# Encoder layer on one core: an order of its own for every engine after the last w_in product, and the first head's columns copied in SBUF

## The chip, the cores and the metric

The kernel runs on one core of a Trainium2 chip. The metric is the time of one execution in device microseconds, the median of the runs; less is better. A profiled execution is a run of its own, with its own time.

## The reference

One encoder layer is computed for two sequences, 256 and 1024 tokens of width 1024, in float32. Everything after the attention is untouched by the change.

```python
u = _layer_norm(x) * (1 + sc1) + sh1
h = u @ w_in
q_a, k_a, v_a, q_lat, kv_lat, k_rope = jnp.split(h, offs, axis=-1)
q_a = _apply_rope(_rms_norm(q_a.reshape(B, S, GQA_HEADS, GQA_HEAD_DIM), gqa_q_norm), *rope_a)
k_a = _apply_rope(_rms_norm(k_a.reshape(B, S, GQA_KV_HEADS, GQA_HEAD_DIM), gqa_k_norm), *rope_a)
o_a = _block_attention(q_a, k_a, v_a, GQA_HEAD_DIM ** -0.5)
q_m = (_rms_norm(q_lat, mla_q_norm) @ w_uq).reshape(B, S, MLA_HEADS, MLA_NOPE_DIM + MLA_ROPE_DIM)
kv = (_rms_norm(kv_lat, mla_kv_norm) @ w_ukv).reshape(B, S, MLA_HEADS, MLA_NOPE_DIM + MLA_V_DIM)
o_m = _block_attention(q_m, k_m, v_m, (MLA_NOPE_DIM + MLA_ROPE_DIM) ** -0.5)
mix = jnp.concatenate([_rms_norm(o_a, grp_norm_a), _rms_norm(o_m, grp_norm_b)], axis=-1) @ w_out
```

The attention has 8 grouped heads (2 key/value heads) and then 8 latent heads (MLA).

## The kernel before

The 1280 tokens are ten tiles of 128 (numbers 0 to 9, `NT` = 10). Every float32 product is three float32r products of a high and a low half (`three`, L209 to 214), so each operand is split: ScalarE makes the high half, VectorE or GpSimd the low one.

`projections` runs the tiles through a pipeline of turns, `for n in TURNS`, with `TURNS` = 15: in turn n the kernel normalises tile n, multiplies tile n - 1 by w_in, makes sums and norms for tile n - 2, and transposes and multiplies by w_uq and w_ukv tiles n - 3 and n - 4. Every engine has a block of its own with this loop (SP L433, TensorE L486, ScalarE L567, GpSimd L692, VectorE L744), and each runs its instructions in the order in which that loop writes them; semaphores do the rest. The last w_in product is in turn 10, so turns 11 to 14 are a tail in which each turn has only a few steps left.

The transposed results go to DRAM by stores on SP's queue (L455): per tile va (2 stores), grouped q, k and rotary k (6), MLA q and kn (4), vm (2). Tile 9's six grouped stores leave from GpSimd's queue (L730). `mla_tr` (L364) names the buffers of the MLA results; the last tile has its own, in the tiles of x.

`attention` begins with head 0. Its q and k lie in slot 0 of a ring of three slots (`head_slots`), each q_a, q_b, k_a, k_b of 128 x 1280. `load_first_heads` (L173) brings heads 0 and 1 from DRAM on SP, `set_ones` (L187) sets the rows and columns of ones on GpSimd, which also loads head 0's values (L741). Slot 0 lies at fixed addresses over w_in and w_uq of the first stage, so its loads wait for products with both.

Attention starts with `maxima` (L1188): approximate scores of head 0, of which VectorE takes the row maxima (L1353) and TensorE a transpose (L1219). ScalarE's queue then puts the row of maxima into q_b (L1323), after `k.all_read`, which waits for all reads of the projections' buffers:

```python
eng.wait_ge(t_ready, len(order))
eng.wait_ge(kv_ready, 2 * NT)
for done in (vm_lo, qm_roped, qk_ready, lat_ready, lath_ready):
    eng.wait_ge(done, NT)
```

Only then come the exact `scores` (L1137; L1156, L1157), the exponentials on ScalarE (L1289, L1293), their low halves on VectorE (L1345) and `values` on TensorE. GpSimd loads head 2 and all later ones (L1041), after `k.all_stored`, all stores of the projections.

## Time and profile before

| | |
|---|---|
| median of 3 runs | 1755.82 us (1753.86 to 1757.39) |
| profiled execution, own time | 1759.77 us |
| its span | 1757.8 us |
| TensorE busy | 1631.2 us, 93% of the span |
| VectorE, ScalarE, GpSimd busy | 67%, 48%, 31% |
| mean granted TensorE clock | 0.965 of full speed |

Times in the trace count from the span's start. The projections fill about the first 295 us, the attention goes to about 770 us, the rest is the output projection and the feed-forward part. TensorE's granted clock has two levels, 2.4 GHz (1.0) and 1.2 GHz (0.5).

### The profile page before, as it was taken

Reading aid. Unit: us, or ns where it says so; the run is one execution under the profiler, and the core shown is the slowest. Engines: PE = TensorE matmul, PEld = TensorE weight load, DVE = VectorE, ACT = ScalarE, POOL = GpSimd, SP = SyncE. Lnnn points to the kernel's source line nnn. Section 1 sums busy time; section 2 is a strip of 40 time slices with the busy share of each in tenths; the row PEclk is TensorE's granted clock in tenths of the full one; section 3 lists DMA queues with packets and bytes.
Section 4 is the critical chain, followed back from the end, with each engine's and each line's share of the span. In section 5 each row is a group of like instructions: output and inputs, shape, how many; then the busy total and the mean of one; then the engine's idle time right before and its main releaser. Section 6 shows DMA issues by size and latency. Waiting matters only on the chain.

```text
span 1757.8 us, 24129 instructions
## 1 busy us (share of the span) xinstructions
PE 1631.2 (93%) x8925; PEld 1394.1 (79%) x8925; DVE 1171.4 (67%) x1579; ACT 844.7 (48%) x1443; POOL 537.1 (31%) x541
## 2 busy tenths in 40 slices
PE   4899965899999999998986999999999999999998
PEld 2898863566666777777766999999999999788886
DVE  3888885687877787648886455445544555655698
ACT  3566643576766766775535333333333334444430
POOL 1133333210212222001242555555555654031000
PEclk8999987899999999999997999999999999999999
DMA  9234448563554545144343443454444446955752
GB/s 363 76 106 122 118 135 211 149 201 116 164 122 113 126 119 122 38 138 154 108 155 121 156 133 123 128 156 156 137 125 137 156 151 225 334 175 175 234 181 102
DMA packets 174949, 266.37 MB, mean 152 GB/s; under 512 B 20568, under 2 KB 117592, under 8 KB 171248
## 3 DMA queue, kind: packets, MB, share of 16 engines
q1 hardware_dynamic: 152476, 172.31, 30.7%
q0 software_dynamic: 20016, 75.71, 14.9%
q10 hardware_dynamic: 2340, 16.80, 3.0%
q8 instruction: 72, 1.18, 0.3%
q14 instruction: 45, 0.37, 0.1%
HBM read 177.82 MB, written 86.87 MB: 151 GB/s over the span
## 4 chain that ended last, share of the span: by engine, by line
PE 67%; issue 10%; DVE 9%; ACT 5%; POOL 4%; DMA 3%; SPq 2%; ACTq 0%; POOLq 0%; DVEq 0%
PE pair L212 18%; PE pair L213 18%; PE pair L214 18%; PE pair L1213 3%; PE pair L1159 2%; PE pair L1160 2%; PE pair L1161 2%; DVE max_col L1353 2%; PE pair L1156 1%; PE pair L1157 1%; POOL qm_tr L723 1%; ACT p_f L1289 1%; DMA w_ada_first<-in_w_ada 1%; PE pair L1240 1%; PE pair L1613 1%
## 5 line engine op out<-in xcount | busy, mean ns | idle before, releaser
L212 PE MATMUL pair<-x_s_hi,gate_up_hi 128*128 128x384 f32 (+1 forms) x704 | 217.8, 309 | 4.5 <-issue 4.5
L214 PE MATMUL pair<-x_s_hi,gate_up_lo 128*128 128x384 f32 (+1 forms) x704 | 217.7, 309 | 0.0
L213 PE MATMUL pair<-x_s_lo,gate_up_hi 128*128 128x384 f32 (+1 forms) x704 | 217.6, 309 | 0.0
L1289 ACT ACTIVATE p_f<-pair 128x1024 f32<-128x1024 f32 (+1 forms) x144 | 140.7, 977 | 138.4 <-PE pair L1157 67.4
L1345 DVE TENSOR_TENSOR p_lo<-p_f,p_hi 128x1024 fp32r<-128x1024 f32 (+1 forms) x144 | 167.2, 1162 | 42.8 <-ACT p_hi L1293 42.4
L1353 DVE TENSOR_REDUCE max_col<-pair 128x1 f32<-128x1024 f32 x128 | 155.7, 1221 | 53.7 <-PE pair L1213 53.7
L1877 DVE TENSOR_TENSOR gate_up_lo<-gate_up_raw,gate_up_hi 128x512 fp32r<-128x512 f32 x86 | 99.9, 1165 | 82.5 <-ACT gate_up_hi L1869 82.3
L212 PE MATMUL pair<-down_hi,hidden_hi 128*128 128x512 f32 x385 | 150.0, 390 | 2.2 <-ACT sum_f L2501 1.7
L214 PE MATMUL pair<-down_hi,hidden_lo 128*128 128x512 f32 x385 | 149.8, 389 | 0.0
L213 PE MATMUL pair<-down_lo,hidden_hi 128*128 128x512 f32 x385 | 149.8, 389 | 0.0
L1293 ACT ACTIVATE p_hi<-p_f 128x1024 fp32r<-128x1024 f32 (+1 forms) x144 | 145.8, 1013 | 4.6
L212 PEld LDWEIGHTS pair<-x_s_hi,gate_up_hi 128*128 128x128 f32 x704 | 133.4, 189 | 5.0 <-issue 5.0
L213 PEld LDWEIGHTS pair<-x_s_lo,gate_up_hi 128*128 128x128 f32 x704 | 133.6, 190 | 0.0
L214 PEld LDWEIGHTS pair<-x_s_hi,gate_up_lo 128*128 128x128 f32 x704 | 133.5, 190 | 0.0
L212 PE MATMUL pair<-x_even_hi,gate_up_hi 128*128 128x384 f32 (+1 forms) x352 | 110.3, 313 | 4.0 <-POOL gate_up_lo L1877 4.0
L212 PE MATMUL pair<-p_hi,v_hi 128*65 128x512 f32 (+1 forms) x288 | 112.0, 389 | 2.1 <-DVE p_lo L1345 1.3
L214 PE MATMUL pair<-x_even_hi,gate_up_lo 128*128 128x384 f32 (+1 forms) x352 | 110.2, 313 | 0.0
L213 PE MATMUL pair<-x_even_lo,gate_up_hi 128*128 128x384 f32 (+1 forms) x352 | 110.1, 313 | 0.0
L213 PE MATMUL pair<-p_lo,v_hi 128*65 128x512 f32 (+1 forms) x288 | 109.9, 382 | 0.0
L214 PE MATMUL pair<-p_hi,v_lo 128*65 128x512 f32 (+1 forms) x288 | 109.9, 382 | 0.0
L1213 PE MATMUL pair<-k_a,q_a 128*128 128x512 f32 (+3 forms) x288 | 93.5, 409 | 17.0 <-DMA k_a<-ka_t_hi_rows 8.6
L2342 DVE TENSOR_TENSOR hidden_lo<-hidden_f,hidden_hi 128x640 fp32r<-128x640 f32 x77 | 68.9, 894 | 54.5 <-ACT down_hi L2337 54.3
(309 smaller groups left out, 4130.9 us busy)
## 6 DMA issues: line engine op xcount, KB each, us to landing
w_ada_late<-in_w_ada ACTq DMA_DIRECT2D x16, 1024.0 KB, 5.1
hidden_f<-hidden_sums_rows SPq DMA_DIRECT2D x44, 320.0 KB, 3.1
hidden_rows<-hidden_a SPq DMA_DIRECT2D x39, 320.0 KB, 2.5
gate_up_raw<-in_w_gate SPq DMA_DIRECT2D x44, 256.0 KB, 3.6
gate_up_raw<-in_w_up SPq DMA_DIRECT2D x44, 256.0 KB, 4.1
down_blocks<-in_w_down SPq DMA_DIRECT2D x44, 256.0 KB, 4.4
down_sums_rows<-down_blocks POOLq DMA_DIRECT2D x22, 512.0 KB, 3.9
down_f<-down_sums_rows SPq DMA_DIRECT2D x44, 256.0 KB, 3.4
```

Source lines behind the costliest of these rows:

```text
L212: pe.matmul(out, a[0], b[0], start=start, stop=False, skip_group_check=onto)
L213: pe.matmul(out, a[0], b[1], start=False, stop=False, skip_group_check=onto)
L214: return pe.matmul(out, a[1], b[0], start=False, stop=stop, skip_group_check=onto)
L1159: pe.matmul(dst, ks[0][n][0:DM + 1, kk], qs[0][s][0:DM + 1, q], start=True, stop=False)
L1160: pe.matmul(dst, ks[1][n][0:DM, kk], qs[0][s][0:DM, q], start=False, stop=False)
L1213: mm = pe.matmul(dst, qs[0][s][0:w, q], ks[0][n][0:w, key], start=True, stop=True)
L1289: act.activation(pf[:, c % PS, 0:w], src, ACT.Exp, scale=scale).then_inc(e_done, 1)
L1293: act.activation(ph[0][:, c % PS, 0:w], pf[:, c % PS, 0:w], ACT.Copy).then_inc(p_hi, 1)
L1345: dve.tensor_tensor(ph[1][:, c % PS, 0:w], pf[:, c % PS, 0:w], ph[0][:, c % PS, 0:w], ALU.subtract).then_inc(p_lo, 1)
L1353: dve.reduce_max(mcol[:, NTP + i:NTP + i + 1], a_pair(m)[:, :, :].rearrange("p a b -> p (a b)"), AX.X).then_inc(a_free, 1)
L1877: eng.tensor_tensor(w_op[p][1][:, :, :], source[p], w_op[p][0][:, :, :], ALU.subtract).then_inc(k.w_lo, 1)
L2342: dve.tensor_tensor(k.h_op[m][1][:, :], k.h_raw[m][:, :], k.h_op[m][0][:, :], ALU.subtract)
```

## The change

Tiles 8 and 9 are called A and B now. The loop of turns ends after turn 10 (`TURNS = range(NT + 1)`), and the rest of each engine's work is written out by hand; the steps became functions with the tile as argument. All engines agree on the order of the transposes in the tail, which fixes the banks that they use.

```diff
-                k.win = [k.sb(weights, f"w_in_{s}", [P, KT, W_IN], F32R) for s in ("hi", "lo")]
                 k.wuq = ...
                 k.wukv = ...
+                k.win = [k.sb(weights, f"w_in_{s}", [P, KT, W_IN], F32R) for s in ("hi", "lo")]
...
+EARLY_TILES = NT - 2
+def copy_first_head(k, eng, t, q_hi, q_lo, k_hi, k_lo):
+    cols = slice(t * P, (t + 1) * P)
+    head = lambda x: x[0:DA, 0, :]
+    approx = [(qa[0][0:DA, cols], head(q_hi)), (qa[0][DA:P, cols], head(q_lo)), (ka[0][0:DA, cols], head(k_hi)), (ka[0][DA:P, cols], head(k_hi))]
+    exact = [(qb[0][0:DA, cols], head(q_hi)), (kb[0][0:DA, cols], head(k_lo))]
...
+        # SP
+        store_grouped(A - 1)
+        sp.wait_ge(h_ready, len(BANKS_H) * NT)
+        sp.wait_ge(out_q, 32 * EARLY_TILES)
+        sp.wait_ge(out_k, 64 * EARLY_TILES)
+        load_first_head(k, sp)
+        store_mla(A - 2); store_vm(A - 1); store_va(B)
+        copy_tile(A); store_grouped(A); copy_tile(B)
+        store_mla(A - 1); store_vm(A)
+        grouped_stored(sp)
+        load_second_head(k, sp)
+        store_mla(A); store_vm(B); store_mla(B)
+        # TensorE
+        lat_tr(A); qk_tr(A); up_q(A); lat_tr(B); up_kv(A); qk_tr(B)
+        mla_transposes(A - 1); up_q(B); mla_transposes(A); up_kv(B); mla_transposes(B)
+        # ScalarE
+        take_latents(A); mla_hi(A - 2); vm_high(A - 1); root(B); take_grouped(A); take_q(A)
+        va_high(B); take_latents(B); take_kv(A); take_grouped(B); take_mla(A - 1); mla_hi(A - 1)
+        vm_high(A); take_q(B); take_mla(A); mla_hi(A); take_kv(B); take_mla(B); vm_high(B); mla_hi(B)
+        # GpSimd
+        squares(B); mla_low(A - 2); vm_low(A - 1); va_low(B)
+        set_one_row(k, pool)
+        for dst, src in grouped(B): pool.dma_start(dst, src).then_inc(k.last_out, 16)
+        vm_low(A); mla_low(A - 1)
+        grouped_stored(pool)
+        pool.wait_ge(out_qm, 32 * (A + 1))
+        pool.wait_ge(out_kn, 32 * (A + 1))
+        set_one_columns(k, pool)
+        for dst, src in zip(k.vs, k.va): pool.dma_start(...)
+        vm_low(B); mla_low(B)
+        # VectorE
+        gqa_low(A - 1); sums(B); split_latents(A); norms(B); gqa_low(A); mla_rope(A - 1)
+        split_latents(B); gqa_low(B); mla_rope(A); mla_rope(B); mla_low(A)
```

The diff is cut: calls share a line, the engine's name is put ahead of its part, and some waits are left out. w_in is allocated after w_uq and w_ukv, so slot 0 lies over w_in alone. `load_first_head` brings head 0's first 1,024 columns (64 x 1024, six loads); `copy_first_head` copies the 128 columns of A and of B from the transposed tiles in SBUF (six copies of 64 x 128 each), and `scores` and `maxima` wait for loads and copies. A's transposed results go to the memory of the split tiles u (`u_raw`), B's grouped ones to u_t and x_hat. `load_second_head` is a load of its own, after all grouped stores. The ones in k (`set_one_row`) and in v (`set_one_columns`) are set at different places.

ScalarE after the last copy of kv in turn 10 (its first row is the second half of tile 7's kv; norm_factors is the square root for B, latents_t the copy of A's latents, qa_tr of A's grouped q). Before:

```order
L689 ACTIVATE kv_mla<-pair 128x512 [waits vm_lo_done,kv_ready]
L609 ACTIVATE norm_factors<-norm_sums,eps 128x12 [waits sums_ready]
L623 ACTIVATE qm_tr_hi<-qm_tr 96x1024 [waits pj_t_free]
L624 ACTIVATE kn_tr_hi<-kn_tr 128x512
L629 ACTIVATE vm_hi<-kv_mla 128x512 [waits out_vm,kv_free]
L634 ACTIVATE va_hi<-h 128x128 [waits out_va,h_free]
L643 ACTIVATE latents_t<-pair 128x384 [waits lath_ready,pj_t_ready]
L650 ACTIVATE qa_tr<-pair 128x512 [waits out_qa,pj_t_ready]
```

Now:

```order
L761 ACTIVATE kv_mla<-pair 128x512 [waits vm_lo_done,kv_ready]
L719 ACTIVATE latents_t<-pair 128x384 [waits lath_ready,pj_t_ready]
L700 ACTIVATE qm_tr_hi<-qm_tr 96x1024 [waits pj_t_free]
L701 ACTIVATE kn_tr_hi<-kn_tr 128x512
L707 ACTIVATE vm_hi<-kv_mla 128x512 [waits out_vm,kv_free]
L695 ACTIVATE norm_factors<-norm_sums,eps 128x12 [waits sums_ready]
L726 ACTIVATE u_raw<-pair 128x512 [waits pj_t_ready]
L730 ACTIVATE u_raw<-pair 128x128 [waits pj_t_ready]
L731 ACTIVATE u_raw<-pair 32x128
```

A's latents stand ahead of the square root and of all the high halves.

SP's queue around the first heads (slot 0 is q_a_50, k_a_52, q_b_51, k_b_53, slot 1 q_a_54 and q_b_55). Before, after tile 8's vm:

```order
L455 DMA vm_lo_rows<-vm_lo 128x512
L183 DMA q_a_50<-qa_t_hi_rows 64x1280 [waits out_qa,out_ka,kv_ready,last_grouped_out,qm_ready,h_ready]
L183 DMA q_a_50<-qa_t_lo_rows 64x1280
L183 DMA k_a_52<-ka_t_hi_rows 64x1280 x2
L183 DMA q_b_51<-qa_t_hi_rows 64x1280
L183 DMA k_b_53<-ka_t_lo_rows 64x1280
L183 DMA q_a_54<-qa_t_hi_rows 64x1280
L183 DMA q_a_54<-qa_t_lo_rows 64x1280
L183 DMA q_b_55<-qa_t_hi_rows 64x1280
L455 DMA qm_t_hi_rows<-qm_tr_hi 96x8x128 [waits qm_lo_done]
```

Now, after tile 7's grouped stores:

```order
L499 DMA kr_t_lo_rows<-ka_tr 32x128
L186 DMA q_a_50<-qa_t_hi_rows 64x1024 [waits out_ka,out_qa,h_ready]
L186 DMA q_a_50<-qa_t_lo_rows 64x1024
L186 DMA k_a_52<-ka_t_hi_rows 64x1024 x2
L186 DMA q_b_51<-qa_t_hi_rows 64x1024
L186 DMA k_b_53<-ka_t_lo_rows 64x1024
L499 DMA qm_t_hi_rows<-qm_tr_hi 96x8x128 [waits qm_lo_done]
L499 DMA qm_t_lo_rows<-qm_tr 96x8x128
L499 DMA kn_t_hi_rows<-kn_tr_hi 128x4x128 [waits kn_lo_done]
L499 DMA kn_t_lo_rows<-kn_tr 128x4x128
L499 DMA vm_hi_rows<-vm_hi 128x512 [waits vm_lo_done]
```

The loads moved ahead of the MLA stores of tiles 6 to 9 and are shorter, and head 1 went elsewhere.

GpSimd from the ones on (x_tile and x_hat are B's MLA results; the vm_lo row is B's). Before:

```order
L191 MEMSET v_hi 128x10x2 [waits at_pool_link]
L192 MEMSET v_lo 128x10x2 [waits at_pool_link]
L714 TENSOR_TENSOR vm_lo<-kv_mla,vm_hi 128x512 [waits out_vm,vm_hi_done]
L741 DMA v_hi<-va_hi_rows 128x10x64 [waits out_va]
L741 DMA v_lo<-va_lo_rows 128x10x64
L723 TENSOR_TENSOR x_tile<-x_tile 96x1024 [waits qm_hi_done,kn_lo_done,qm_lo_done]
L725 TENSOR_TENSOR x_hat<-x_hat 128x512 [waits kn_hi_done]
```

Now:

```order
L875 TENSOR_TENSOR kn_tr<-kn_tr,kn_tr_hi 128x512 [waits kn_hi_done]
L218 MEMSET v_hi 128x10x2 [waits qk_ready,out_qm,lat_ready,out_kn,first_exact_in,out_va,first_approx_in,qm_lo_done,last_grouped_out,kn_lo_done,out_ka,out_qa]
L219 MEMSET v_lo 128x10x2 [waits at_pool_link]
L218 MEMSET v_hi 128x10x2 [waits at_pool_link]
L219 MEMSET v_lo 128x10x2 [waits at_pool_link]
L218 MEMSET v_hi 128x10x2 [waits at_pool_link]
L219 MEMSET v_lo 128x10x2 [waits at_pool_link]
L909 DMA v_hi<-va_hi_rows 128x10x64
L909 DMA v_lo<-va_lo_rows 128x10x64
L868 TENSOR_TENSOR vm_lo<-kv_mla,vm_hi 128x512 [waits out_vm,vm_hi_done]
L873 TENSOR_TENSOR x_tile<-x_tile 96x1024 [waits qm_hi_done]
L875 TENSOR_TENSOR x_hat<-x_hat 128x512 [waits kn_hi_done]
```

B's vm_lo row stood ahead of the loads of v and now stands behind them and behind columns of ones that wait for out_qm and out_kn, the MLA stores.

## Rows read from the trace of the kernel before

**Rows 1.** Windows: stretch, PE, PEld, DVE, ACT, POOL busy (count), PEclk, DMA, GB/s
```profile
250.00:300.00 50.00, 25.82 (x95) 20.23 (x95) 27.41 (x45) 21.80 (x44) 23.34 (x25) 0.65 0.71 181
```

**Rows 2.** The chain of waits, 225 to 345 us: start, length, what held it
```profile
279.31 4.99 DMA kr_t_lo_rows<-ka_tr
```

**Rows 3.** TensorE's timeline: start us, us, line, operation, form [idle before <-releaser]
```profile
237.54 0.35 PE L214 MATMUL pair<-w_in_hi,u_lo 128*128 128x416 f32 x1
...
255.42 0.69 PE L212 MATMUL pair<-w_uq_hi,latents_t_hi 128*128 128x384 f32 x1 [1.24 <-DVE latents_t_lo L809]
...
259.42 1.90 PE L492 MATMUL pair<-ident,q_mla 128*96 128x128 f32 x8
...
294.83 4.49 PE L1213 MATMUL pair<-k_a,q_a 128*128 128x512 f32 x10 [8.59 <-DMA k_a<-ka_t_hi_rows]
...
311.93 0.56 PE L1156 MATMUL pair<-q_a,k_a 128*128 128x256 f32 x1 [4.06 <-issue]
...
335.80 0.63 PE L1213 MATMUL pair<-k_a,q_a 128*128 128x512 f32 x2
```

**Rows 4.** The timeline of ScalarE, 250 to 307 us
```profile
250.57 0.30 ACT L609 ACTIVATE norm_factors<-norm_sums,eps 128x12 f32<-128x12 f32 x1 [4.67 <-DVE norm_sums L802]
...
252.97 0.47 ACT L643 ACTIVATE latents_t<-pair 128x384 f32<-128x384 f32 x1
...
306.65 0.85 ACTq L1323 DMA_DIRECT2D q_b<-neg_max_row  x1
```

**Rows 5.** The timeline of VectorE, 245 to 274 us
```profile
245.98 0.29 DVE L751 TENSOR_TENSOR q_mla_rotated<-q_mla,rope_tables 128x128 f32<-128x128 f32 x1
...
247.63 0.69 DVE L837 TENSOR_TENSOR qa_tr<-qa_tr,qa_tr_hi 128x512 fp32r<-128x512 f32 x1
...
250.37 0.17 DVE L802 TENSOR_TENSOR norm_sums<-norm_sums,inv_n 128x12 f32<-128x12 f32 x1
...
255.54 2.34 DVE L818 SCALAR_TENSOR_TENSOR latents<-h,norm_factors,gain_lat 128x256 f32<-128x256 f32 x1
...
265.92 0.18 DVE L755 TENSOR_TENSOR qk_out<-h,q_mla_rotated 128x16 f32<-128x16 f32 x1
...
269.61 1.15 DVE L808 CAST latents_t_hi<-latents_t 128x384 fp32r<-128x384 f32 x1 [1.68 <-ACT latents_t L643]
...
270.80 2.58 DVE L809 TENSOR_TENSOR latents_t_lo<-latents_t,latents_t_hi 128x384 fp32r<-128x384 f32 x1
```

**Rows 6.** One line over the whole run: ns shortest/median/longest, first and last start
```profile
L809 DVE TENSOR_TENSOR latents_t_lo<-latents_t,latents_t_hi x10: 559/2626/2645, 83.0 to 270.8; 128x384 fp32r<-128x384 f32 x10
```

**Rows 7.** Timeline of SP's queue, 284 to 310 us: one issue each
```profile
284.39 0.51 SPq L183 DMA_DIRECT2D q_a<-qa_t_hi_rows  x1
...
291.27 7.87 SPq L455 DMA_DIRECT2D kn_t_hi_rows<-kn_tr_hi  x1
...
299.18 4.20 SPq L455 DMA_DIRECT2D kn_t_lo_rows<-kn_tr  x1
...
308.05 1.91 SPq L455 DMA_DIRECT2D kn_t_lo_rows<-x_hat  x1
```

**Rows 8.** Tile views, issue to landing: ka_tr_hi; kn_t_hi_rows, 225 to 315 us; v_hi
```profile
DMA to landing us min/median/max: 1.6/2.5/4.7
...
DMA to landing us min/median/max: 4.3/4.7/14.8
...
DMA to landing us min/median/max: 4.5/5.6/12.5
```

**Rows 9.** The timeline of GpSimd, 270 to 315 us
```profile
270.51 2.45 POOL L723 TENSOR_TENSOR qm_tr<-qm_tr,qm_tr_hi 96x1024 fp32r<-96x1024 f32 x1
...
284.67 1.26 POOL L714 TENSOR_TENSOR vm_lo<-kv_mla,vm_hi 128x512 fp32r<-128x512 f32 x1 [2.62 <-ACT vm_hi L629]
...
285.88 1.01 POOL L741 DMA_DIRECT2D v_hi<-va_hi_rows  x1
...
313.43 1.16 POOL L1114 MEMSET k_b<- 1x1280 f32 x1 [21.75 <-DMA kn_t_lo_rows<-x_hat]
```

More of the change, by code:

```diff
@@ L397, in groups @@
         return ([0, 1] if n < NT else []) + ([2, 3, 4] if 0 <= n - 3 < NT else []) + ([5, 6, 7] if 0 <= n - 4 < NT else [])
-    TURNS = range(NT + 5)
-    ON_VECTOR = NT - 2
+    TURNS = range(NT + 1)
+    A, B = NT - 2, NT - 1
+    LAT, QK, MLA = (2,), (3, 4), (5, 6, 7)
     order = [(n, g) for n in TURNS for g in groups(n)]
+    for t, after, part in ((A, 3, LAT), (A, 3, QK), (B, 3, LAT), (B, 3, QK), (A - 1, 4, MLA), (A, 4, MLA), (B, 4, MLA)):
+        order += [(t + after, g) for g in part]
     number = {ng: m for m, ng in enumerate(order)}
@@ new lines, in take_q, with take_mla @@
+        def take_q(t):
+            for half in range(2):
+                act.wait_ge(qm_ready, 2 * t + half + 1)
+                if half == 0 and t >= 2:
+                    act.wait_ge(t_ready, number[t - 2 + 4, 6] + 1)
+                act.activation(qms[:, t % 2, half * 4 * DM:(half + 1) * 4 * DM], bank(k, 6 + half)[:, 0:4 * DM], ACT.Copy).then_inc(qm_free, 1)
+        def take_mla(t):
+            q_out, _, k_out, _ = mla_tr(t)
+            if 1 <= t < A:
+                act.wait_ge(out_qm, 32 * t)
+            for g in range(2):
+                src = take(t + 4, 5 + g)
+                act.activation(q_out[:, 4 * g:4 * g + 4, :], src[0:DM, :].rearrange("p (q c) -> p q c", c=P), ACT.Copy).then_inc(t_free, 1)
+            src = take(t + 4, 7)
+            if 1 <= t < A:
+                act.wait_ge(out_kn, 32 * t)
+            act.activation(k_out, src.rearrange("p (q c) -> p q c", c=P), ACT.Copy).then_inc(t_free, 1)
@@ L586, in _, with take_kv @@
+        def take_kv(t):
+            for half in range(2):
+                act.wait_ge(kv_ready, 2 * t + half + 1)
+                if half == 1 and t >= 2:
+                    act.wait_ge(vm_lo, t - 1)
+                act.activation(kvs[:, t % 2, half, :], bank(k, 6 + half)[:, :], ACT.Copy).then_inc(kv_free, 1)
         act.wait_ge(k.eps_ready, 1)
@@ L684, in _ @@
-            if 0 <= b < NT:
-                for half in range(2):
-                    act.wait_ge(kv_ready, 2 * b + half + 1)
-                    if half == 1 and b >= 2:
-                        act.wait_ge(vm_lo, b - 1)
-                    act.activation(kvs[:, b % 2, half, :], bank(k, 6 + half)[:, :], ACT.Copy).then_inc(kv_free, 1)
+            if b >= 0:
+                take_q(b)
+            if c >= 0:
+                take_mla(c)
+            if b >= 0:
+                take_kv(b)
+        take_latents(A)
@@ new lines, in _ @@
+        for n in TURNS:
+            if n >= 2:
+                squares(n - 2)
+                va_low(n - 2)
+            if n >= 4:
+                vm_low(n - 4)
+            if n >= 5:
+                mla_low(n - 5)
+        squares(B)
+        mla_low(A - 2)
+        vm_low(A - 1)
+        va_low(B)
+        pool.wait_ge(h_ready, len(BANKS_H) * NT)
+        pool.wait_ge(va_lo, NT)
+        set_one_row(k, pool)
+        pool.wait_ge(q_lo, NT)
+        pool.wait_ge(k_lo, NT)
+        for dst, src in grouped(B):
+            pool.dma_start(dst, src).then_inc(k.last_out, 16)
@@ new lines, in _ @@
+        pool.wait_ge(k.ones, 1)
+        vm_low(A)
+        mla_low(A - 1)
+        grouped_stored(pool)
+        pool.wait_ge(lat_ready, NT)
+        pool.wait_ge(qk_ready, NT)
+        pool.wait_ge(out_qm, 32 * (A + 1))
+        pool.wait_ge(out_kn, 32 * (A + 1))
+        pool.wait_ge(out_v, 32 * NT)
+        pool.wait_ge(qm_lo, A)
+        pool.wait_ge(kn_lo, A)
+        set_one_columns(k, pool)
+        for dst, src in zip(k.vs, k.va):
+            pool.dma_start(dst[:, 0, :, 0:VD].bitcast(F32), rows(src[:, 0:VD])).then_inc(k.first_in[2], 16)
@@ L743, in _ @@
+        vm_low(B)
+        mla_low(B)
     @block.vector
@@ L883, in _ @@
                 moments(n + 2)
[L884 removed]
+            if n >= 3:
                 split_latents(n - 3)
[L886 removed]
+            if n >= 2:
                 norms(n - 2)
[L888 to L891 removed]
+        gqa_low(A - 1)
+        sums(B)
+        split_latents(A)
+        norms(B)
+        gqa_low(A)
+        mla_rope(A - 1)
+        split_latents(B)
+        gqa_low(B)
+        mla_rope(A)
+        mla_rope(B)
+        mla_low(A)
 def cols_of(src):
```

453 lines of the change are left out of this document (256 added, 197 removed).

## Prediction, made before the change was run

> **What bounds the kernel now.** I read the page first: TensorE is busy 93% of the span, so time can only be won where it stands. The windows show where that is: from 250 to 300 us it is busy 25.82 of 50 us, at a granted clock of 0.65 [rows 1]. That stretch is the seam between the projections and the attention. The chain of waits says what ends last there: a store of the last tile's rotary key lands, and only then are the first heads loaded [rows 2]. The timeline of TensorE gives the marks. The last w_in product starts at 237.54. The last but one tile's w_uq product starts at 255.42. The first attention product starts at 294.83, after 8.59 us on the load of k_a. The first exact scores start at 311.93, after 4.06 us in which only a small transfer is under way [rows 3]. From there on TensorE hardly stops, so a microsecond off 311.93 is a microsecond off the end. I take 311.93 as the place where the gain is measured.
>
> **What stays.** Up to the turn that holds the last w_in product every engine has the same order, so I keep the old times to about 246. Durations below are of the profiled execution (1759.77 us of its own, 3.95 above the median of 1755.82).
>
> **Part 1, the order of the projections' tail.** Tiles count from 0; A is 8, B is 9.
> ScalarE stood at the square root of tile B until 250.57, waiting for VectorE's sums, with A's latents behind it at 252.97 [rows 4]. They now come first, right after A's latent transposes: some 6.5 us earlier, at 246.4. The next holder is VectorE. It is free at 246, does the low halves of tile 7 and the sums (247.63 to 250.54: 2.9 us [rows 5]), so to 248.9, and then splits A's latents. That split took 1.15 us and 2.58 us beside a busy GpSimd [rows 5], though the second instruction's shortest is 0.559 [rows 6]. GpSimd works on tile 6's low halves then, so I take the long price: 252.8, against 255.4 before. The rest of the tail is TensorE's own work in a row. A's w_uq product takes 4.0 (255.42 to 259.42 [rows 3]), and I give B's the same: 8.0. A w_ukv product is six matmuls of 512 columns where w_uq has twelve of 384, so 4.0 x 6/12 x 512/384 = 2.7, twice: 5.3. Eight transposes of q took 1.90 [rows 3], 0.24 each; three tiles have twelve of q and kv, 8.6 in all, and B's latents, q and k nine more, 2.1. Together 8.0 + 5.3 + 8.6 + 2.1 = 24.0, and 0.5 for hand-offs. That ends at 277.3.
> What could be late inside it is VectorE. B's norms took from 255.54 to 266.10 with 1.1 of low halves inside, and their first product 2.34 beside GpSimd [rows 5], which is idle at that place now. I take 7.0: 252.8 + 7.0 = 259.8, just when TensorE wants them (252.8 + 4.0 + 2.7 + 0.7 for three transposes = 260.2). Then come A's low halves (1.1), a rope (245.98 to 247.63: 1.65 [rows 5]), B's split (1.0, beside an idle GpSimd) and B's low halves (1.1), so the last grouped columns stand in SBUF at about 265.
> The old kernel began attention at 294.83; by this part alone it would begin at 277.3, or 17.5 sooner.
>
> **Part 2, the first head by columns.** Removed: the wait of SP's load for tile B's stores (it ended at 284.3, when the transfer of [rows 2] landed) and for the w_uq and w_ukv products, which no longer lie under slot 0. The six loads of 1,024 columns now wait for tile 7's stores alone: issued from 247 (six at about 0.5), landed at 251.5. Before, nine loads of 2.95 MB left from 284.39, and the next store that did not fit behind them was freed at 299.14, 14.7 us later [rows 7]. For 1.57 MB I take 2 us and 12.7 x 1.57/2.95 = 6.8: landed by 260.3.
> Added: six copies SBUF to SBUF for each of A and B, 32 KB each. No row shows such a copy. The nearest are stores of 16 and 64 KB (1.6 to 4.7 us to land, 2.5 in the middle [rows 8]). They overlap, so I count 0.5 us of queue each and one landing. SP's queue, in its order: tile 6's q_mla and kn stores stand behind the loads and are freed at 260.3, then 1.9 for kn_lo (as the last one [rows 7]), tile 7's values and B's va to 264, A's copies to 267, A's six stores to 270, B's copies to 273, landed at 275.5. That is before 277.3: the copies are hidden by about 2 us.
> The Trainium skill, "DMA: Bandwidth & Descriptors", Rules for kernel authors, says that transfers under 64 KB pay mostly overhead and should be coalesced, which speaks against these copies. No run here has shown it yet; it is the third rival.
>
> **Part 3, the new wait.** GpSimd now holds B's low half of v_mla (vm_low) behind the ones columns, and those wait until tile A's q_mla and kn stores have landed, since v's slots lie over their buffers. ScalarE's first row of maxima waits for every vm_low, and SP's last stores do too. So attention's first exact scores hang on this chain. SP goes on from 273: tile 7's MLA stores need GpSimd's low halves (B's six grouped stores to 269, vm_low 1.26, q 2.45 [rows 9], kn half as much), so 273 to 277; v of A to 278.5; the second head's three loads to 280.3; A's q_mla stores to 281.3. The kn stores stand behind 0.98 MB of loads: 278.5 + 2 + 4.2 = 284.7, then 1.9 to 4.2 for kn_lo [rows 7], and 3.5 to land (issue done at 309.96, GpSimd released at 313.43 [rows 7, 9]): 290.1 to 292.4. I take 291. Then six small memsets (1.0, an estimate: one of 1280 columns takes 1.16), two loads of v (1.01 each), vm_low 1.26 [rows 9], and hand-offs: 295.6. The row's transfer took from 306.65 to 311.93, 5.3 us [rows 3, 4]. The scores begin at 300.9.
> Without this wait the row would be ready at 277.3 + 11.7 (294.83 to the row's issue at 306.6) = 289.0, so 6.6 us of the 17.5 go back.
>
> **The sum.** 311.93 - 300.9 = 11.0 us. The profiled execution would be 1748.8, the median 1755.82 - 11.0 = **1744.8**.
> Behind it two loads must be in time. Values: issued by 294, 5.6 us to land, 12.5 at worst [rows 8], so by 306.5; they are needed 11.3 us after the scores, at 312.2. Head 2: everything stored at 304 to 306, then 1.2 of memset and some 10 to load, 317; its first maxima came at 335.80 [rows 3], now 324.8. Both have 5 us or more to spare.
> Bounds of the forecast: a quicker row transfer (3 us) and a short kn_lo give 15; SP 5 us later gives 6. So 1740 to 1750 for this case alone.
>
> **Rivals.**
> 1. *The wait on A's stores is over in time.* If SP is not held by its loads, A's stores land by 284 and the row goes out at 289.0. For it: the last kn store, with no load before it, took 1.91 us to issue. Against: nine loads held one for 7.87 us [rows 7]. Time: 17.6 off, 1738.2. Chance 0.20.
> 2. *The queue stalls as it did.* In the old trace, from the kn_hi issue at 291.27 to landing was 14.8 us [rows 8], and the pair took 12.07 to issue. If both MLA stores behind loads cost that, the first puts SP 6.2 us later than I count, the second 6.4 more: A's stores land at 303.6, the row goes out at 308.2, scores at 313.5, **1.5 us slower than before**: 1757.3. It turns from gain to loss where A's stores land after 302. Against: there are six and three loads in front now, not nine. Chance 0.10, of which 0.04 beyond 3.5 us slower.
> 3. *The copies don't overlap.* At 2.5 us one after another, A's six end at 279 and B's at 297, 2.2 after the old start: 1758.0. The small stores that a tile already issues together take 4.7 us at most to land [rows 8], so chance 0.03. The page named above gives 2.0 us fixed and bytes over 436 GB/s, which is 2.1 us for each copy, an estimate, and with it nearly the same time.
> 4. *The gain is used up in the attention's start.* If v or head 2 lands later than the 5 us to spare, each further microsecond is lost; half the gain gone gives 1750. Chance 0.10.
> 5. The change orders only hand-offs and moves nothing that ends last: 1755.8. Against: the idle time of [rows 1]. Chance 0.02.
>
> **How the numbers follow.** The forecast has 0.55. Two runs of this kernel can be told apart from about 0.2%, 3.5 us. Faster by more: 0.55 + 0.20, most of rival 4 and a few of 2: 0.84. Within it: 0.11. Slower: 0.05. The range 1737 to 1752.5 holds the forecast's own and rivals 1 and 4, and leaves out 2, 3 and 5.
>
> **What would show it.** Right: latents of A on ScalarE near 246, TensorE's first attention product near 277, then a wait of some 6 us between the row of maxima on VectorE and ScalarE's transfer, put down to GpSimd or to a store of kn. Wrong: that wait is nought (rival 1); kn's issue takes over 6 us twice (rival 2); the first product waits for a copy (rival 3); values or head 2 are waited for (rival 4).

## The result, and the profile after the change

The changed kernel runs in 1746.12 us (median of 4 runs, 1745.28 to 1746.42); the kernel before, on the same chip, in 1756.22 (1753.86 to 1757.39). The ratio is 0.9945, 95% interval 0.9933 to 0.9956: faster by 7.7 to 11.8 us, 9.7 in the middle; the forecast was 11.0. The profiled execution of the changed kernel took 1746.42 us of its own, with a span of 1744.5.

The same stretch as in [rows 1], the windows view of the kernel after (stretch, its length, then busy time and count of PE, PEld, DVE, ACT, POOL, granted clock, DMA share, GB/s):

```profile
250.00:300.00 50.00, 25.21 (x106) 18.52 (x107) 32.60 (x53) 20.20 (x40) 18.75 (x23) 0.74 0.82 220
```

TensorE is busy for no longer in the window than before, 25.2 of 50 us, at a granted clock of 0.74 against 0.65. The DMA engines are busy for 0.82 of the time against 0.71. So the window's idle time has not shrunk: the tail takes less of the window, and a new idle time stands behind it. TensorE's timeline of the kernel after shows both, where [rows 3] had 255.42, 294.83 and 311.93:

```profile
243.77 0.49 PE L572 MATMUL pair<-ident,latents 128*128 128x128 f32 x3
...
251.47 0.69 PE L239 MATMUL pair<-w_uq_hi,latents_t_hi 128*128 128x384 f32 x1 [5.51 <-DVE latents_t_lo L981]
...
272.69 1.08 PE L572 MATMUL pair<-ident,q_mla 128*96 128x128 f32 x8 [3.33 <-DVE q_mla L925]
...
274.79 3.35 PE L1394 MATMUL pair<-k_a,q_a 128*128 128x512 f32 x8
...
287.27 1.19 PE L1394 MATMUL pair<-k_a,q_a 128*128 128x512 f32 x2 [1.08 <-DMA q_b<-qa_t_hi_rows]
299.13 0.55 PE L1336 MATMUL pair<-q_a,k_a 128*128 128x256 f32 x1 [10.66 <-issue]
```

The first attention product stands at 274.79 instead of 294.83, and no DMA is named before it. The first exact scores stand at 299.13 instead of 311.93, behind 10.66 us of idle time put down to nothing ("issue"). Who held them, the timelines of VectorE, ScalarE and GpSimd tell:

```profile
286.23 0.28 DVE L1542 TENSOR_SCALAR neg_max_row<-pair 10x128 fp32r<-10x128 f32 x1 [0.47 <-PE pair L1400]
```

```profile
244.47 0.48 ACT L719 ACTIVATE latents_t<-pair 128x384 f32<-128x384 f32 x1
...
282.84 0.63 ACT L707 ACTIVATE vm_hi<-kv_mla 128x512 fp32r<-128x512 f32 x1 [7.07 <-DMA vm_lo_rows<-vm_lo]
...
295.35 0.85 ACTq L1504 DMA_DIRECT2D q_b<-neg_max_row  x1
```

```profile
271.18 1.31 POOL L875 TENSOR_TENSOR kn_tr<-kn_tr,kn_tr_hi 128x512 fp32r<-128x512 f32 x1
291.01 0.12 POOL L218 MEMSET v_hi<- 128x20 f32 x1 [18.52 <-DMA kn_t_lo_rows<-x_hat]
...
293.92 1.27 POOL L868 TENSOR_TENSOR vm_lo<-kv_mla,vm_hi 128x512 fp32r<-128x512 f32 x1
...
304.50 1.16 POOL L1294 MEMSET k_b<- 1x1280 f32 x1 [5.79 <-DMA kn_t_lo_rows<-x_hat]
```

The row of maxima was ready at 286.51, but its transfer left ScalarE only at 295.35, 0.16 us after GpSimd's vm_low ended (293.92 + 1.27). vm_low stood behind the ones columns, and these behind 18.52 us of waiting for a store of kn_t. That is the chain of Part 3. Last, SP's queue, as in [rows 7]:

```profile
249.96 0.51 SPq L186 DMA_DIRECT2D q_a<-qa_t_hi_rows  x1
...
254.91 1.80 SPq L499 DMA_DIRECT2D kn_t_hi_rows<-kn_tr_hi  x1
256.76 2.25 SPq L499 DMA_DIRECT2D kn_t_lo_rows<-kn_tr  x1
...
273.54 0.60 SPq L198 DMA_DIRECT2D k_b<-x_hat  x1
...
283.13 2.09 SPq L499 DMA_DIRECT2D kn_t_hi_rows<-u_raw  x1
285.26 2.23 SPq L499 DMA_DIRECT2D kn_t_lo_rows<-x_hat  x1
295.22 0.34 SPq L499 DMA_DIRECT2D vm_hi_rows<-vm_hi  x1
```

Behind the first head's six loads the two kn issues took 1.80 and 2.25 us, where nine loads had held them for 7.87 and 4.20. Behind the second head's three loads they took 2.09 and 2.23.

**One zero for all executions.** The tail does not begin at the same place of every span: tile A's latent transposes start at 245.07 in the profile before, at 243.77 in the one after, and between 243.9 and 245.4 in the experiments. Below, "+31.0" means 31.0 us after that start. By it the first product moved from +49.76 to +31.02 and the scores from +66.86 to +55.36: 11.5 us.

### The profile page after: what moved, and what is told of

Read it like the earlier page. It is cut to its first block, busy times and chain, and to the rows that moved or that the text cites. A ratio compares the mean times of both kernels' runs of the same rounds, so it can differ in the third digit from the quotient of the medians.

```text
span 1744.5 us, 24148 instructions
## 1 busy us (share of the span) xinstructions
PE 1620.7 (93%) x8925; PEld 1384.8 (79%) x8925; DVE 1169.8 (67%) x1579; ACT 844.9 (48%) x1443; POOL 536.4 (31%) x541
## 4 chain that ended last, share of the span: by engine, by line
PE 70%; DVE 15%; ACT 6%; issue 4%; DMA 3%; SPq 2%; POOL 1%; ACTq 0%; DVEq 0%; POOLq 0%
PE pair L239 19%; PE pair L240 19%; PE pair L241 19%; PE pair L1394 3%; PE pair L1339 2%; PE pair L1340 2%; PE pair L1341 2%; PE pair L1336 1%; PE pair L1337 1%; DMA w_ada_first<-in_w_ada 1%; DVE max_col L1534 1%; SPq L499 1%; ACT p_f L1470 1%; PE pair L1421 1%; ACT p_hi L1474 1%
```

## The experiments

My theory: the tail's order moved the first product, and GpSimd's wait for tile A's stores, with vm_low(B) behind it, now sets the scores. Rivals: another wait sets them (the second head, head 2, the DMA engines), or the copies and early loads moved the first product. Each run was timed beside the kernel before. Ratios are to that; marks are from each run's TensorE and ScalarE timelines.

| run | first product | row leaves | scores | median us | ratio, 95% interval |
|---|---|---|---|---|---|
| before | +49.76 | +61.58 | +66.86 | 1754.0 to 1756.6 | 1 |
| after | +31.02 | +51.58 | +55.36 | 1746.12 | 0.9945 (0.9933 to 0.9956) |
| e1_vm_first | +30.98 | +42.82 | +46.49 | 1735.57 | 0.9886 (0.9873 to 0.9900) |
| e1b_both_first | +30.98 | +42.82 | +46.49 | 1736.59 | 0.9889 (0.9875 to 0.9903) |
| e2_whole_loads | +33.44 | +53.14 | +57.00 | 1746.77 | 0.9951 (0.9938 to 0.9965) |
| e3_whole_vm_first | +33.45 | +44.79 | +48.88 | 1738.76 | 0.9906 (0.9892 to 0.9920) |
| e4_second_late | +31.09 | +49.27 | +53.24 | 1741.82 | 0.9932 (0.9919 to 0.9944) |
| e10_old_order_vm | +49.65 | +61.38 | +65.64 | 1756.92 | 1.0015 (1.0006 to 1.0023) |
| e7_values_before_q | +41.09 | +52.94 | +57.11 | 1746.79 | 0.9959 (0.9946 to 0.9972) |
| e8_old_order_one | +40.07 | +53.03 | +58.44 | 1747.80 | 0.9966 (0.9955 to 0.9977) |
| e6_latents_late | +33.67 | +45.46 | +49.03 | 1737.46 | 0.9904 (0.9891 to 0.9917) |
| e5_rope_alone | +30.24 | +41.57 | +46.41 | 1734.30 | 0.9888 (0.9873 to 0.9903) |
| e9_rope_copies | +28.89 | +40.60 | +45.33 | 1732.68 | 0.9881 (0.9868 to 0.9895) |
| e12_values_ahead | +28.72 | +40.86 | +44.59 | 1743.71 | 0.9932 (0.9918 to 0.9945) |

### The new wait taken away: e1_vm_first and e1b_both_first

```diff
         mla_low(A - 1)
+        vm_low(B)
         grouped_stored(pool)
...
         set_one_columns(k, pool)
...
-        vm_low(B)
         mla_low(B)
```

Expected of the first:

> The low half of tile B's values (vm_low) moves on GpSimd ahead of the wait for tile A's stores; its MLA low half stays behind the ones columns. Theory (the new wait binds): the low half runs at about 283.4, as soon as ScalarE's high half is there; the negated row of maxima is then last (286.2 in the kernel after), its transfer is issued at about 286.7 instead of 295.35 and takes 3.8, so the first masked scores of head 1 stand at 290 to 291 instead of 299.13, and the time falls by 8 to 8.7 us against the kernel after, to about 1737.6 to 1738.2. Rival (head 2 comes next): all stores still end at about 303, head 2 lands at about 315, and the maxima of head 2 would stand at about 314: then 1 to 2 us of it are given back (1739 to 1740). Rival (the stores' landing slows whatever comes, so the row transfer meets A's stores on the DMA engines): the scores stand at 293 or later and the time is 1740 or more. Rival (the wait binds nothing): 1746, as the kernel after.

Measured: 1735.57 us, ratio 0.9886. GpSimd and TensorE of this run:

```profile
284.11 1.26 POOL L868 TENSOR_TENSOR vm_lo<-kv_mla,vm_hi 128x512 fp32r<-128x512 f32 x1 [11.23 <-ACT vm_hi L707]
291.49 0.12 POOL L218 MEMSET v_hi<- 128x20 f32 x1 [6.12 <-DMA kn_t_lo_rows<-x_hat]
```

```profile
275.07 4.38 PE L1394 MATMUL pair<-k_a,q_a 128*128 128x512 f32 x10
...
287.80 1.19 PE L1394 MATMUL pair<-k_a,q_a 128*128 128x512 f32 x2 [1.31 <-DMA q_b<-qa_t_hi_rows]
290.58 0.55 PE L1336 MATMUL pair<-q_a,k_a 128*128 128x256 f32 x1 [1.59 <-issue]
```

The stores land where they did (the ones columns start at 291.49), the first product stands where it did, and the scores come 8.87 us sooner (+46.49 against +55.36). The theory holds. In time it is 0.0059 of the ratio, 10.4 us; the two intervals don't touch.

In the second run tile B's MLA low halves go ahead as well, with a semaphore of their own for B's last stores (the diff is cut, its waits are left out):

```diff
         mla_low(A - 1)
+        vm_low(B)
+        mla_low(B)
         grouped_stored(pool)
...
-            store(... for d in k.qm_t], [qh.bitcast(F32), q], out_qm)
+            store(... for d in k.qm_t], [qh.bitcast(F32), q], out_qm if t < B else out_9)
```

> As the run with vm_low ahead, and tile B's MLA low halves ahead too, with a semaphore of their own for B's two last stores. Theory: scores at 290 to 291 as there; B's last stores are issued by about 292 instead of about 298, everything is stored by about 297 instead of 303 and head 2 lands some 6 earlier, so if head 2 held that run this one is 1 to 2 us faster than it, about 1737.6; if the difference is under 0.5 us, head 2's arrival did not bind. Rival (two more kn stores beside the row transfer and the second head's load): the row transfer takes over 5 us and the time is 1739 or more.

Everything is stored 3.0 us sooner (+56.8 against +59.8, the start of the k_b memset), not 6: from the issue of B's last kn store to that memset passed 8.1 us, against 4.7 in e1_vm_first, with GpSimd's two loads of v issued beside it (292.24 and 293.24). The time is the same. Head 2 does not bind there.

### The copies taken away: e2_whole_loads and e3_whole_vm_first

```diff
-EARLY_TILES = NT - 2
+EARLY_TILES = NT
...
-        load_first_head(k, sp)
         store_mla(A - 2)
         store_vm(A - 1)
         store_va(B)
-        copy_tile(A)
         store_grouped(A)
-        copy_tile(B)
+        grouped_stored(sp)
+        load_first_head(k, sp)
         store_mla(A - 1)
```

> No copies: the first head's queries and keys are loaded whole (1280 columns, six loads) once every grouped store has landed, as in the kernel before, with all the rest as in the kernel after. Theory (copies set when attention starts, and A's stores when the wait ends, and these six loads stand before A's MLA stores in the queue): first product at about 282 instead of 274.8, row at about 294, A's MLA stores land at about 297, scores at about 305; the time is 5 to 7 us above the kernel after, 1751 to 1753. Rival (the wait hides what the copies give): the scores stand where they do now (299 to 300) and the time is 1746 to 1747. Rival (the copies give nothing, whole loads land as early): first product before 277, and the time is 1745 to 1747 with A's stores landing earlier.

> The two edits together: whole loads, and vm_low ahead of the wait. Theory: the row of maxima is then last in both cases; first product at about 282, row at about 294, scores at about 298, time 1744.5 to 1746; against the run with vm_low ahead alone the copies are then worth 7 to 8 us, more than where the wait binds. Rival (first product not later than with copies): as the run with vm_low ahead, 1738.

Both expectations were too high: 1746.77 and 1738.76 were measured. TensorE and SP of e2_whole_loads:

```profile
277.61 1.62 PE L1388 MATMUL pair<-k_a,q_a 128*128 128x512 f32 x6 [0.81 <-DMA k_a<-ka_t_hi_rows]
```

```profile
262.32 0.42 SPq L497 DMA_DIRECT2D kr_t_lo_rows<-u_raw  x1
269.43 0.51 SPq L186 DMA_DIRECT2D q_a<-qa_t_hi_rows  x1
```

With the new order tile B's columns are stored so soon that six whole loads leave at 269.43 and hold the first product for 0.81 us only. TensorE was itself 1.6 us later there (ready at +32.6 instead of +31.0): B's w_uq product (3.4 us instead of 2.2) and its last transposes of q (1.94 instead of 1.08) took longer, at granted clocks of 0.61 and 0.50. The copies are worth 2.4 us at the first product, 1.6 at the scores with the new wait and 2.4 without it. In time that is 0.0006 and 0.0020 of the ratio, with intervals that overlap. So 16.3 of the 18.7 us at the first product come without the copies and the early loads, and these are worth little here. That leaves the order, the first half of the theory, with the rest of SP's new queue, the place of w_in and the own buffers, which stay in this run.

### What sets the landing of A's stores: e4_second_late

```diff
         store_vm(A)
-        grouped_stored(sp)
-        load_second_head(k, sp)
         store_mla(A)
+        grouped_stored(sp)
+        load_second_head(k, sp)
         store_vm(B)
```

> On the kernel after: the second head's three loads stand behind tile A's MLA stores in the queue instead of ahead of them; nothing else. Theory (the landing of A's stores sets the row's transfer): without 0.98 MB ahead of them the stores are issued 1.9 us earlier and their kn pair stalls less (2.9 as tile 7's, instead of 4.4); they land at 287.5 to 289 instead of 291.0, scores at 295.5 to 297.5 instead of 299.1, time 1742.5 to 1744.5. The second head's load then lands at about 292, still before the scores. Rival (what lands is set by the DMA engines' total load): landing at 291 and 1746, as the kernel after. Rival (second head late binds): maxima of head 1 not before 296, and the time is 1746 or more.

As expected: the kn pair took 1.45 and 1.39 us to issue, the stores landed 2.3 us sooner (the ones columns at +44.9 against +47.2), the scores 2.1 sooner, and the second head (6.75 us of waiting at its first maxima) was still ahead of them:

```profile
290.17 0.12 POOL L218 MEMSET v_hi<- 128x20 f32 x1 [16.12 <-DMA kn_t_lo_rows<-x_hat]
```

```profile
294.50 1.19 PE L1394 MATMUL pair<-k_a,q_a 128*128 128x512 f32 x2 [6.75 <-DMA q_b<-qa_t_hi_rows]
298.49 0.55 PE L1336 MATMUL pair<-q_a,k_a 128*128 128x256 f32 x1 [2.80 <-issue]
```

The time, 1741.82, is below the expected 1742.5 to 1744.5; its interval overlaps that of the kernel after.

### The order put back: e10_old_order_vm, e7_values_before_q, e8_old_order_one, e6_latents_late

All four keep vm_low(B) ahead, so they stand against e1_vm_first (+30.98, 1735.57). The first gives TensorE, ScalarE and VectorE the tail's old order, turn by turn. ScalarE's part:

```diff
-        take_latents(A)
+        root(B)
         mla_hi(A - 2)
         vm_high(A - 1)
-        root(B)
+        va_high(B)
+        take_latents(A)
         take_grouped(A)
         take_q(A)
...
+        mla_hi(A)
+        vm_high(B)
         take_mla(B)
-        vm_high(B)
         mla_hi(B)
```

> The first of the two single edits kept (vm_low ahead of the wait, the row of maxima ends last), and in the tail TensorE, ScalarE and VectorE go back to the order of the kernel before, turn by turn; copies, own buffers and w_in's place stay. Theory (the order is what moved the start of attention, the copies little): first product at 284 to 287 instead of 275.1, since the old order's last transposes ended at 286.2 in the kernel before; row at about 296 to 298, scores at 300 to 302 instead of 290.6, so 9 to 11 us above the run with vm_low ahead alone: 1745 to 1747. Rival (the early loads and the copies moved it): the first product stands within 3 us of 275 and the time within 3 us of 1735.6.

It took 1756.92: by the ratios 0.0129 or 22.6 us more than e1_vm_first, twice what I expected, and 0.06 to 0.23% more than the kernel before. The waits of TensorE from 251 to 300 us (line, what it waited for, total, times, longest), and ScalarE:

```profile
PE pair L572 <- ACT x_tile L750: 16.6, 1, 16.6
PE pair L572 <- ACT latents_t L719: 9.2, 2, 6.9
PE pair L239 <- DVE latents_t_lo L981: 3.7, 2, 3.1
```

```profile
277.94 0.62 ACT L701 ACTIVATE u_raw<-x_hat 128x512 fp32r<-128x512 f32 x1
292.94 0.63 ACT L707 ACTIVATE vm_hi<-kv_mla 128x512 fp32r<-128x512 f32 x1 [14.38 <-DMA vm_lo_rows<-vm_lo]
293.47 1.06 ACT L750 ACTIVATE x_tile<-pair 96x512 f32<-96x512 f32 x2
```

One pair makes half of it. vm_high(B) waits until tile A's values are stored, since it writes the same buffer. With the new queue those land late, and the copies of B's transposed q and kn stand behind it. In the kernel before, with the old queue, the same pair in the same order waited for 0.61 us:

```profile
283.96 0.63 ACT L629 ACTIVATE vm_hi<-kv_mla 128x512 fp32r<-128x512 f32 x1 [0.61 <-DMA vm_lo_rows<-vm_lo]
```

To test that, the pair alone was swapped in e1_vm_first, and put right in the old-order run:

```diff
-        take_mla(B)
         vm_high(B)
+        take_mla(B)
```

> On the run with vm_low ahead: one pair swapped on ScalarE, the high half of tile B's values (vm_high) again ahead of the copies of B's transposed q_mla and kn, as in the kernel before; all else as there. Theory (in the old-order run it was this pair that cost the 16.6 us on TensorE, since vm_high waits until tile A's values have landed): vm_high waits until 283.4, the copies start at 284.0, first product at 286 instead of 275.1, row at 297.5, scores at 301 instead of 290.6; time 1745 to 1747. Rival (the old-order run lost its time in the other places of the order): first product within 2 us of 275 and the time 1735 to 1738.

> The old-order run (TensorE, ScalarE and VectorE in the order of the kernel before, vm_low ahead of the wait) with this one pair in the order of the kernel after: copies of B's q_mla and kn ahead of vm_high. Theory: B's q transposes at 276.5 as there, kn's at 279, B's copies in the queue from 276.8 to 280.8, so first product at 281 instead of 294.9, scores at 296 to 297; time 1740.5 to 1742.5: the rest of the order is then worth about 6 us, the pair about 15. Rival (the rest of the order matters as much): first product after 288 and the time above 1748.

```profile
284.08 0.63 ACT L707 ACTIVATE vm_hi<-kv_mla 128x512 fp32r<-128x512 f32 x1 [11.72 <-DMA vm_lo_rows<-vm_lo]
284.62 1.06 ACT L750 ACTIVATE x_tile<-pair 96x512 f32<-96x512 f32 x2
```

e7_values_before_q came out as expected: first product +41.1, time 1746.79. The pair alone costs 10.1 us at the first product and 0.0073 of the ratio. e8_old_order_one missed: 1747.80 us, with the first product at +40.07, between what theory and rival expected. The rest of the old order is worth more than I gave it. A's w_uq product starts at +12.71 instead of +7.75. B's copies, which wait there for low halves behind B's rope, left at +34.6 (+31.5 in e10_old_order_vm), and TensorE waits for one. And the second head, issued 12 us later than in e1_vm_first, holds its maxima for 4.42 us:

```profile
284.69 5.01 PE L1394 MATMUL pair<-k_a,q_a 128*128 128x512 f32 x12 [2.44 <-DMA k_a<-x_hat]
...
299.92 1.19 PE L1394 MATMUL pair<-k_a,q_a 128*128 128x512 f32 x2 [4.42 <-DMA q_b<-qa_t_hi_rows]
```

At the first product the two nearly add up: 10.1 for the pair and 9.1 for the rest, 18.7 for both. These are prices in the new queue. In the old one the pair's wait was 0.61 us, and no run puts that queue back, so what the new order alone gives in it is not shown. The last of the four puts back only ScalarE's order at the start of the tail:

```diff
-        take_latents(A)
+        root(B)
         mla_hi(A - 2)
         vm_high(A - 1)
-        root(B)
+        va_high(B)
+        take_latents(A)
         take_grouped(A)
         take_q(A)
-        va_high(B)
         take_latents(B)
```

> On the run with vm_low ahead: ScalarE takes up tile A's latents as in the kernel before, behind the root of tile B, tile 6's high halves, tile 7's values and tile B's va; all else as there. Theory: latents at about 253 instead of 244.8, VectorE's split at 253.5 instead of 249.9 and again beside GpSimd's low halves (3.7 instead of 1.9), so tile A's w_uq product 5 us later (257 instead of 251.9) and scores 4 to 5.5 later; time 1739.5 to 1741. As I had priced it before the change was run (255.4 to 252.8): 2.6, 1738.2. Rival (other waits of the tail hide it): under 1.5 us, 1735.6 to 1737.

```profile
255.36 0.69 PE L239 MATMUL pair<-w_uq_hi,latents_t_hi 128*128 128x384 f32 x1 [3.10 <-DVE latents_t_lo L981]
```

The first w_uq product of tile A starts at +10.84 instead of +7.75, 3.1 us later, and the scores stand 2.5 us later: the 2.6 of the prediction's Part 1, not the 4 to 5.5 that I wrote here. VectorE's split takes 3.7 us, as I said, but it starts earlier than I counted, since the sums' last operation takes 0.17 us where it took 1.92 beside GpSimd in the kernel after. In time it is 0.0018 of the ratio, with overlapping intervals.

### Going further: e5_rope_alone, e9_rope_copies, e12_values_ahead

In the kernel after, TensorE waits 3.33 us for VectorE's rope of tile B (272.69 above). e5_rope_alone makes GpSimd wait for that rope, on top of e1_vm_first; e9_rope_copies also puts B's copies ahead of A's grouped stores; e12_values_ahead also puts the stores of B's values ahead of A's MLA stores.

```diff
         pool.wait_ge(k.ones, 1)
+        pool.wait_ge(qm_roped, NT)      # e5, e9, e12
         vm_low(A)
...
-        store_grouped(A)                # e9, e12
         copy_tile(B)
+        store_grouped(A)
...
-        store_mla(A)                    # e12
         store_vm(B)
+        store_mla(A)
```

> On the run with vm_low ahead: GpSimd starts the low halves of tile A's values and tile 7's MLA only when VectorE's rope of tile B is done. In the run with vm_low ahead the rope's last three operations take 1.55 + 2.33 + 1.23 = 5.1 us beside GpSimd; tile A's, without it, 0.42 + 0.29 + 0.29 = 1.0. Theory (the two engines slow each other, and the rope is on the path to the first product): the three take about 1.0, the rope ends at about 269 instead of 273.0, and the first product moves from 275.1 up to the landing of B's copies, 274.5 or so: 0.3 to 1 us sooner, time 1734.5 to 1735.5, and its wait is then put down to a copy. Rival (the slow operations have another cause, such as the start of a clock or a DMA): still 5 us, and the time as the run with vm_low ahead, 1735.6.

The rope's last three operations, in e1_vm_first and then here:

```profile
267.84 1.55 DVE L923 TENSOR_TENSOR q_mla<-q_mla,rope_tables 128x256 f32<-128x256 f32 x1
269.43 2.33 DVE L924 TENSOR_TENSOR q_mla<-q_mla,q_mla_rotated 128x128 f32<-128x128 f32 x1
271.79 1.23 DVE L925 TENSOR_TENSOR q_mla<-q_mla,q_mla_rotated 128x128 f32<-128x128 f32 x1
```

```profile
269.20 0.42 DVE L924 TENSOR_TENSOR q_mla<-q_mla,rope_tables 128x256 f32<-128x256 f32 x1
269.65 0.29 DVE L925 TENSOR_TENSOR q_mla<-q_mla,q_mla_rotated 128x128 f32<-128x128 f32 x1
269.98 0.29 DVE L926 TENSOR_TENSOR q_mla<-q_mla,q_mla_rotated 128x128 f32<-128x128 f32 x1
```

```profile
275.59 1.63 PE L1395 MATMUL pair<-k_a,q_a 128*128 128x512 f32 x6 [1.11 <-DMA k_a<-x_hat]
```

5.1 us become 1.0, and the first product now waits for a copy, 0.7 us sooner than in e1_vm_first. The time, 1734.30, cannot be told from it.

> As the run with the rope alone, and tile B's six copies stand ahead of tile A's six grouped stores in the queue. Theory: copies land by about 271 and no longer bind; TensorE's transposes of B's q follow w_ukv at 269.4, ScalarE's copies of w_ukv's result set the rest, first product at 272.5 to 273, row and scores 2 to 2.5 us earlier than in the run with vm_low ahead (scores at about 288.3), time 1733 to 1734. Rival (A's grouped stores, 4 us later, hold the second head's loads, and these the scores): second head lands after 288.5 and the time is 1735.6 or more.

First product +28.89, 2.1 us sooner, no wait for a copy. But the row's transfer took 4.73 us to the scores instead of 3.67, so the scores gained 1.2. 1732.68 is the lowest median of all, 0.9881, though e1_vm_first and e5_rope_alone can't be told from it. It is faster than the kernel before and than the kernel after: their intervals lie apart from its own.

> On the fastest run so far (rope alone, B's copies ahead of A's grouped stores, vm_low ahead of the wait): the stores of tile B's values stand ahead of tile A's MLA stores in SP's queue. There the row's transfer took 4.7 us to the scores, against 3.7 in the run with vm_low ahead alone. Theory (it meets tile A's MLA stores on the DMA engines, since it now leaves 1.8 us sooner): with those stores 2 to 3 us later it takes 3.7 to 4.0 and the scores come 0.7 to 1 us sooner after the row; the whole time changes by less than can be told apart, 1731 to 1733. Rival (it meets the second head's load): 4.7 as there. Rival (v's load, now later because it waits for A's stores, is late): the first values product over 12 us after the scores and the time 1734 or more.

The transfer takes 3.73 us again, as the theory has it, and the scores come earliest of all runs, at +44.59. Yet the time is 1743.71, by the ratios 0.0051 or 9 us more than e9_rope_copies. TensorE says where:

```profile
289.27 0.55 PE L1337 MATMUL pair<-q_a,k_a 128*128 128x256 f32 x1 [0.18 <-issue]
...
322.20 1.19 PE L1395 MATMUL pair<-k_a,q_a 128*128 128x512 f32 x2 [6.73 <-DMA q_b<-qa_t_hi_rows]
```

Head 2 is late by 6.73 us. GpSimd and VectorE of this run, and last VectorE's same operation in e9_rope_copies:

```profile
311.45 1.16 POOL L1295 MEMSET k_b<- 1x1280 f32 x1 [10.03 <-DMA kn_t_lo_rows<-x_hat]
```

```profile
297.91 2.39 DVE L1527 TENSOR_TENSOR p_lo<-p_f,p_hi 128x512 fp32r<-128x512 f32 x1
```

```profile
298.17 0.68 DVE L1527 TENSOR_TENSOR p_lo<-p_f,p_hi 128x512 fp32r<-128x512 f32 x1
```

The memset of k_b, behind which head 2 is loaded, starts 8.0 us later than in e9_rope_copies (+66.77 against +58.74). 3.3 us of that are the edit's own: A's MLA stores land later, and with them the ones columns, B's MLA low halves and B's last stores. The other 4.7 are the landing. The store of B's kn_lo, on which "everything stored" waits, left at 302.10 and took 9.1 us to land, against 298.62 and 4.4 in e9_rope_copies. At 302.07 ScalarE had issued a load of 1,024 KB (w_ada_late), which stands ahead of that store only here. From the store's issue to the memset passed 4.6 to 5.4 us in twelve of the fourteen kernels, 8.1 in e1b_both_first, beside v's loads, and 9.35 here. That loads of another queue held these two stores is read from the rows; no run takes a load away.

It is the half of the prediction's rival 4 that speaks of head 2. Head 2's margin was 9.6 us in the kernel after (its last load issued at 307.02, 6.0 to land, maxima at 322.58), and is 0.7 in e1_vm_first (306.39, 6.2, 313.29) and e9_rope_copies (305.79, 6.6, 313.07).

The values' first product comes 13.2 us after the scores (11.9 in e9_rope_copies), but not for want of v, as the second rival has it: v's last load landed at 301.2, 1.3 us ahead of that product. What was slow is the first low half of the exponentials on VectorE, 2.39 us instead of 0.68: GpSimd's low halves of B, 3.5 us later here (297.38 against 293.90), ran beside it.

## Why the prediction was right

Each mark of the prediction, moved to the common zero by subtracting 245.07:

| step | forecast | measured |
|---|---|---|
| ScalarE takes A's latents | +1.3 | +0.7 |
| A's w_uq product starts | +7.7 | +7.70 |
| first attention product | +32.2 | +31.02 |
| B's last copy issued | +27.9 | +30.4 |
| row leaves, without the wait | +43.9 | +42.8 (e1_vm_first) |
| A's MLA stores landed | +45.9 | +47.2 |
| vm_low(B) ends | +50.5 | +51.4 |
| row's transfer to scores | 5.3 | 3.78 |
| scores | +55.8 | +55.36 |

**Part 1** held to 1.2 us at the first product, and its first step, 2.6 us by ScalarE's order, is what e6_latents_late shows (3.1 at the product, 2.5 at the scores). Both sums behind it were right by errors that cancel, and that is luck. VectorE took up A's split 1.9 us later than I counted, since the sums' last operation took 1.92 us beside GpSimd, and then made it in 1.9 us instead of 3.7. For the rest I counted 24.0 us of TensorE's work at the durations of the old tail and 0.5 of hand-offs. The windows view from 251 to 275 us has 16.2 us of work at a granted clock of 0.86 (0.71 from 255 to 287 before): B's w_uq product took 2.2 us, not 4.0. And TensorE stood for 7.3 us between products, behind ropes above all: B's took 5.8 us instead of 1.65, beside GpSimd's low halves that I had charged to SP's queue alone. What I did not see is that one pair on ScalarE carries half of this part in the new queue (e7_values_before_q, 10 us).

**Part 2** was right that no copy is waited for, and wrong on the margin. A's six copies, A's six grouped stores and B's six copies took SP 4.6, 4.2 and 3.7 us instead of 3 each, so the last copy left 2.5 us later than forecast, though the hold behind the first head's loads, scaled by bytes from the old one, was priced too long (kn_hi's issue ended at +12.9 instead of +15.2). What I overlooked helped: the first product needs only the q_a and k_a copies, four of a tile's six. The last of these was issued at 272.3 and landed in 1.9 us, 0.6 us ahead of the product; the forecast was about 2. In e5_rope_alone, where TensorE was ready sooner, the product waits for that copy. Rival 3 fell: the copies left mostly 0.6 us apart, and B's landed in 1.7 to 1.9 us, A's in 2.3 to 4.3, overlapping. Its price counted the first product alone. A's MLA stores stand behind the copies in the queue, so by the prediction's own chain the scores would have come 24 us later too, at about 325. The Trainium skill ("DMA: Bandwidth & Descriptors", Rules for kernel authors) says that under 64 KB a transfer pays mostly overhead and is better coalesced. The figures that rival 3 takes from the same page of the Trainium skill (Anatomy of one DMA — SWDGE (gpsimd) path) are a fit for transfers issued by GpSimd, and these copies left on SP's queue. No run coalesces the copies. The twelve were worth 1.6 to 2.4 us and made no run slower.

**Part 3** is the mechanism, and its price was too small: 6.6 us forecast, 8.9 at the scores by e1_vm_first. The stores landed 1.3 us later than forecast and the row was ready 1.1 sooner. vm_low ended 0.9 us late, the row left 1.1 late, and its transfer gave 1.5 back, so that the scores were met to 0.4 us is luck too. Over all runs the transfer took 4.7 to 5.4 us where it left between 1.4 us ahead of a kn_lo store's issue and 0.4 behind (the kernel before, e5_rope_alone, e8_old_order_one, e9_rope_copies), and 3.6 to 4.3 in the others. That pattern is read from the rows; e12_values_ahead, which moves those stores behind the transfer, is the one run that tests it (4.73 to 3.73).

**The premise**, that a microsecond off the scores is one off the end, held: from the scores to the end the profiled executions took 1445.9 us before and 1445.4 after. At the scores the gain is 11.5 us, in the medians 9.7 (7.7 to 11.8).

**The rivals.** Rival 1 asked for A's stores by 284; they landed at 291.0, and what it would have given, 1738.2, is near what taking the wait away gave (1735.57). Rival 2 needed kn stalls of 7.87 and 4.20; they were about 2. Rival 4 did not happen in the kernel after, where head 2 was not waited for; the values' first product came 12.0 us after the scores, against 11.3 before, at a granted clock of 0.52 (299 to 312 us) against 0.65 (312 to 323 us). e12_values_ahead shows its half on head 2.

Open: by the medians e10_old_order_vm, e7_values_before_q and e8_old_order_one took 2 to 4 us longer against the kernel before than their scores' marks say. Their profiles do not show where: from the scores to the end they took 1441.3, 1442.9 and 1442.7 us, less than the 1445.9 of the kernel before, whose profiled execution (1759.77 us) was slower than its medians. Nor did a run put SP's queue or w_in's place alone back.

## What to carry to other kernels

When the order of the last turns is rewritten, look for the instruction that each new wait holds up behind it: here one subtraction of 1.27 us, queued behind a wait that served another buffer, cost 9 us, and moving it ahead of that wait doubled the gain. Before building a detour around a transfer (copies by column), ask whether the new order already makes the plain transfer early enough. And when a wait is gone, follow the next transfers on every queue: a large load that starts at a fixed place of the program can land ahead of the small store that gates the next head.
